# Two unused tiles between the front tiles of a two-layer streaming encoder

## The diff under test

Two tiles that nothing reads or writes are declared: one of 64 bytes per partition before `front`, one of 224 bytes per partition as `front`'s last tile. No instruction changes.

```diff
+        sb("below_front", [P, 16])
         front = ExitStack()
         xhat = sb("xhat", [P, NT, D], F32, front)
         xR = sb("xR", [P, KB, T], F32, front)
         xT_hi = sb("xT_hi", [P, KB, T], FR, front)
...
         pv = sb("pv", [P, H * DV], F32, front)
         att = sb("att", [P, NT, H, CH], F32, front)
         S = sb("S", [P, len(CHUNKS) + 1, 2, DV], F32, front)
+        sb("above_S", [P, 56], F32, front)
         mix = ExitStack()
```

## The computation

```python
def hybrid_layer(x, pos, ...):
    xn = rmsnorm(x, g_mix)
    qa, ka, va, ga, ra, bb, cb, hb, qc, kc, vc = split_cols(xn @ w_in)
    ...   # gated linear attention | short gated conv | differential attention
    x = x + jnp.concatenate([y_a, y_b, y_c], axis=-1) @ w_out
    x = x + ffn(rmsnorm(x, g_ffn))

def swiglu(x, wg, wu, wd):                      # layer 0, D_FF = 2816
    return (jax.nn.silu(x @ wg) * (x @ wu)) @ wd

def moe_ffn(x, w_r, wg, wu, wd):                # layer 1, 8 experts, D_FF_E = 3584
    ...
    for e in range(N_EXPERTS):
        h = jax.nn.silu(xt @ wg[e]) * (xt @ wu[e])
        y = y + gates[:, e:e + 1] * jnp.dot(h, wd[e])
```

## Where the time went without the edit

| What | Before |
| --- | --- |
| time, median (lowest to highest) of 3 runs | 1604.88 us (1604.26 to 1605.59) |
| the profiled execution: its time, its span | 1603.52 us, 1601.5 us |
| busy share of the span: TensorE, VectorE, ScalarE, GpSimd | 97%, 77%, 63%, 15% |
| share of the chain that ended last: TensorE, VectorE, ScalarE, DMA | 85%, 6%, 4%, 2% |
| share of that chain on line 1890 (mixer and dense feed-forward) | 25% |
| 128x320 matmuls with `xT`, `hT`, `y` streamed | 3 x 752, 3 x 176, 3 x 128 |
| 128x512 matmuls of the experts | 3 x 896 and 3 x 448 |
| mean granted TensorE clock | 0.983 |

### Profiler output for the unedited kernel

One profiled execution on the slowest core, in us unless ns is written; L12 is line 12 of the kernel. 1 busy time (PEld: TensorE's weight loads), 2 busy tenths in 40 slices (PEclk: granted clock), 3 DMA queues, 4 the chain that ended last, 5 costly groups with the idle time before them and its releaser, 6 DMA issues.

```text
span 1601.5 us, 21624 instructions
## 1 busy us (share of the span) xinstructions
PE 1546.6 (97%) x8425; PEld 1352.3 (84%) x8425; DVE 1237.5 (77%) x1243; ACT 1002.0 (63%) x1083; POOL 236.8 (15%) x277
## 2 busy tenths in 40 slices
PE   7989899999998999999999999999999999999996
PEld 5978899999997888888888888888888888888885
DVE  4866566663467665898898898898898898898894
ACT  4554433333446445777777777777777777777774
POOL 4802320000151134211001001002002002002000
PEclk8999999999999996999999999999999999999998
DMA  6432544454334257999999999999999999999992
GB/s 174 135 105 80 109 149 142 144 177 152 119 119 131 67 120 250 331 371 374 398 365 369 391 376 364 394 370 371 386 370 374 386 368 373 392 364 365 399 361 85
DMA packets 159029, 435.12 MB, mean 272 GB/s; under 512 B 12296, under 2 KB 66388, under 8 KB 144593
## 3 DMA queue, kind: packets, MB, share of 16 engines
q1 hardware_dynamic: 150708, 420.40, 72.7%
q0 software_dynamic: 5968, 9.93, 2.4%
q10 hardware_dynamic: 2252, 3.41, 0.7%
HBM read 428.09 MB, written 13.34 MB: 276 GB/s over the span
## 4 chain that ended last, share of the span: by engine, by line
PE 85%; DVE 6%; ACT 4%; DMA 2%; issue 1%; POOL 1%; ACTq 0%; POOLq 0%; DVEq 0%
PE bank L1890 25%; PE bank L2343 13%; PE bank L2345 13%; PE bank L2350 13%; PE bank L2356 6%; PE bank L2359 6%; PE bank L2365 6%; DVE cut_lo L1284 2%; ACT cut_hi L883 2%; PE bank L2374 2%; PE bank L1893 1%; DMA ring<-ffn_w_up 1%; ACT pe L982 1%; DMA ring<-w_in 1%; POOL acc L673 1%
## 5 line engine op out<-in xcount | busy, mean ns | idle before, releaser
L1720 DVE TENSOR_TENSOR split_lo<-raw,split_hi 128x2048 fp32r<-128x2048 f32 x336 | 764.3, 2293 | 104.9 <-ACT split_hi L1149 104.2
L1149 ACT CAST split_hi<-raw 128x2048 fp32r<-128x2048 f32 x336 | 640.9, 1912 | 229.3 <-PE bank L2350 149.5
L2343 PE MATMUL bank<-split_hi,xgT_hi 128*128 128x512 f32 x896 | 292.4, 396 | 0.0
L2345 PE MATMUL bank<-split_hi,xgT_lo 128*128 128x512 f32 x896 | 287.5, 390 | 0.0
L1284 DVE TENSOR_TENSOR cut_lo<-ring,cut_hi 128x1024 fp32r<-128x1024 f32 x124 | 154.3, 1246 | 139.3 <-ACT cut_hi L883 139.1
L1890 PE MATMUL bank<-xT_hi,cut_hi 128*128 128x320 f32 x752 | 241.5, 321 | 6.7 <-DVE cut_lo L1284 3.2
L883 ACT CAST cut_hi<-ring 128x1024 fp32r<-128x1024 f32 x124 | 129.7, 1048 | 176.1 <-PE bank L1890 168.3
L2350 PE MATMUL bank<-split_lo,xgT_hi 128*128 128x512 f32 x896 | 239.8, 389 | 0.0
L1890 PE MATMUL bank<-xT_lo,cut_hi 128*128 128x320 f32 x752 | 234.0, 311 | 0.0
L1890 PE MATMUL bank<-xT_hi,cut_lo 128*128 128x320 f32 x752 | 233.9, 311 | 0.0
L2345 PEld LDWEIGHTS bank<-split_hi,xgT_lo 128*128 128x128 f32 x896 | 168.8, 188 | 35.3
(11 more groups left out here) (287 smaller groups left out, 1731.5 us busy)
## 6 DMA issues: line engine op xcount, KB each, us to landing
raw<-moe_w_gate SPq DMA_DIRECT2D x112, 1024.0 KB, 8.1
raw<-moe_w_up SPq DMA_DIRECT2D x112, 1024.0 KB, 7.8
raw<-moe_w_down SPq DMA_DIRECT2D x112, 1024.0 KB, 7.4
ring<-w_in SPq DMA_DIRECT2D x15, 1024.0 KB, 5.5
ring<-ffn_w_gate SPq DMA_DIRECT2D x11, 1024.0 KB, 5.6
ring<-ffn_w_up SPq DMA_DIRECT2D x11, 1024.0 KB, 5.4
ring<-ffn_w_down SPq DMA_DIRECT2D x10, 1024.0 KB, 5.1
ring<-w_out SPq DMA_DIRECT2D x8, 1024.0 KB, 5.0
```

Of the source, the lines that this page charges most:

```text
L1149: return nc.scalar.copy(split_hi[:, i % SR, :], raw_piece(i)).then_inc(hi_ready, 1)
L1720: V.tensor_tensor(split_lo[:, i % SR, :], raw_piece(i), split_hi[:, i % SR, :].bitcast(F32), ALU.subtract).then_inc(lo_ready, 1)
L2343: TE.matmul(o, xgT_hi[:, kk, :], hi[:, w * k + 512 * c:w * k + 512 * c + 512], start=kk == 0, stop=False)
L2345: TE.matmul(o, xgT_lo[:, kk, :], hi[:, w * k + 512 * c:w * k + 512 * c + 512], start=False, stop=False)
```

## Forecast, written ahead of the run

TensorE was taken to set the pace in the dense feed-forward and stretches of the mixer. Gate and up 3.1 to 3.9 us, down 2.3 to 2.9, mixer 3.1 to 3.9: about 9.5 us saved, giving 1595.5 us, between 1587 and 1604.5.

## Timing with the edit

About level: a run takes 0.17% more time than it did.

The changed kernel takes 1606.87 us, the median of 12 runs, against 1604.67 us for 12 runs of the kernel before. The ratio is 1.0017, with a 95% interval from 1.0009 to 1.0024: a loss of about 2.7 us by the ratio, 1.4 to 3.9 by its interval, 2.2 by the medians. The prediction was 1595.5 us.

The account below looks back on a forecast made before the run.

Parts of the forecast that it names:

- The prediction's setting: Dense feed-forward of layer 0: TensorE matmuls without a gap, 168 in 24.92 us; mixer: on the chain between short waits.
- The step that failed: Dense feed-forward: xT triples take 0.4356 us, hT 0.4400; if xT_lo at distance 0 is the reason, it saves about 4.4 ns.
- The two figures beside that comparison: Rounding of starts leaves 3 to 6 ns; chain gives 148.3 ns a matmul for hT, 148.2 for y, 146.3 for xT.
- The terms of the sum: Gate and up 3.1 to 3.9 us, down 2.3 to 2.9, mixer 3.1 to 3.9, experts nothing; together about 9.5 us.
- Down and `y`: Down: 528 matmuls save 2.3 to 2.9 us; mixer: 384 with y share 5.2 to 6.5 us with xT_hi, 60% counted.
- `xT_hi` was to give: Gate and up: 704 matmuls save 3.1 to 3.9 us; mixer: 800 share 5.2 to 6.5 us with y, 60% counted.
- Counting nothing for the experts: Experts: streamed and stationary tiles keep their distance, so no gain or loss; a 512-column matmul takes 0.23 us.
- The way to a slower end: Experts: place itself matters, not distance; 4,032 matmuls losing 2 ns cost 8 us, 5 ns gives about 1615 us; slower 0.09.
- the opposite sign: Experts: the same rule of bare place with the other sign, matmuls gaining instead of losing, would give about 1585 us.

## Afterwards

### Why the prediction was wrong

The prediction's setting held: TensorE sets the pace in the dense feed-forward and in stretches of the mixer, and the place of the streamed tiles does change what a matmul costs there. (Place means here the start of a tile, counted from the start of the weights `cut_hi`, modulo 256 bytes.) It forecast 1595.5 us, faster by about 9.5 us; the kernel became slower, 1606.87 against 1604.67 us, ratio 1.0017 (1.0009 to 1.0024).

**The step that failed** is the reading of one comparison. Triples of matmuls (high by high, high by low, low by high) that stream `xT` took 435.6 ns over nine of them and those that stream `hT` 440.0. Of `xT`, the low part stood at a whole multiple of 256 bytes from the weights; of `hT`, neither part did. The prediction took alignment for the reason ("if the aligned tile is the reason, it saves about 4.4 ns") and extrapolated it to all tiles. The same two numbers fit another reading as well: in `xT` the high and the low part stood at different places (192 and 0), in `hT` at the same place (224 and 224). After the change all parts stand at 0, and every triple of the dense feed-forward takes 440.0 ns, `xT`'s too.

The two figures beside that comparison carried less than they were taken for. Starts rounded to 10 ns leave room for 2.2 to 6.7 ns a triple, not 3 to 6, and over the whole gate and up stage the difference was 3.3 ns (436.7 against 440.0). And the coarse figures of the chain, 148.3 ns a matmul for `hT` against 146.3 for `xT`, don't compare like with like: after the change both cost 440.0 ns a triple, and the chain still gives 24.92 us / 168 = 148.3 and 3.52 us / 24 = 146.7.

**The main cause of the measured loss** is that the change moved `xT_hi` to the place, modulo 256 bytes, where `xT_lo` already was. Before, the triple of each second row of `xT` was cheaper by 7 to 8 ns (432.9 against 440.5 ns a triple); afterwards none was. All kernels of this study with the two parts at the same place modulo 256 bytes show it, whether both stand at 0 or at 192 from the weights: with the piece of 1,224 matmuls on the chain at 179.77 us in three of three, against 178.71 us in four of four that kept `xT`'s old distances. With `xT_hi`, `y` and `hT` at the changed kernel's places, and the experts' tiles at their old place, the time was 1.0010 of before (1.0000 to 1.0019); with `xT_lo` alone moved to the place of `xT_hi` it was 1.0011 (0.9998 to 1.0023); with `xT_hi` and the experts back, and only `y` and `hT` aligned, it was 0.9998 (0.9987 to 1.0008).

**The size** fits within the interval, but only half of it is seen on the chain. 352 triples of gate and up lose 3.3 ns each (436.7 to 440.0), 1.2 us; the piece of the chain holds about 320 of them and shows 1.06. In the mixers 400 triples lose about 2.3 ns (437.2 to 439.5 there), 0.9 us if all of it counts. Together that is at most 2.0 to 2.1 us, against 2.2 us between the medians and 2.7 (1.4 to 3.9) by the ratio. Not all of it does count: of the 0.5 us that would fall to layer 1, its mixer shows about 0.15, compared among kernels with the same pattern of the clock (171.3 against 171.1 us, and 172.0 against 171.9). The profiled pair is 5.2 us apart, and the rest of that is not read as an effect. A part goes with the granted TensorE clock, which fell to 0.50 (1.2 GHz) for short stretches at different places in each profile. In the changed kernel there were four between 80 and 204 us, in the one before none there. In the mixer of layer 1 both had two, of which these are the first, with the stretch ahead of each (columns: start and end, us, busy us of TensorE matmuls, its weight loads, VectorE, ScalarE and GpSimd, granted clock, DMA share, GB/s; before, then after):

```profile
510.00:521.60 11.60, 10.31 (x98) 8.82 (x98) 6.54 (x14) 5.89 (x19) 0.00 (x0) 1.00 0.31 93
521.60:525.00 3.40, 3.40 (x15) 3.40 (x14) 1.38 (x2) 2.11 (x6) 0.00 (x0) 0.50 0.00 0
```

```profile
520.00:530.80 10.80, 8.01 (x67) 6.40 (x65) 6.17 (x16) 3.51 (x11) 0.00 (x0) 1.00 0.18 49
530.80:534.20 3.40, 3.40 (x15) 3.40 (x14) 1.17 (x2) 2.84 (x8) 0.00 (x0) 0.50 0.03 7
```

That mixer, from the last down matmul to the last of the output projection, took 171.1 to 171.3 us in the four kernels whose clock stayed at 1.00 in it, and 171.9 (two), 172.0 and, in the changed kernel, 173.4 us in the four with two such falls. What makes the last 1.4 us of the 173.4 is not known.

**The terms of the sum.** Down and `y`, 912 matmuls, were to give 4.4 to 5.5 ns each: they gave nothing, 24.92 us for 168 matmuls of down before and after. `xT_hi` was to give 4.4 to 5.5 ns for each of its matmuls, two in a triple: instead the triple lost 3.3 ns, about 1.1 ns for each of its three. Counting nothing for the experts agrees with four matmuls in 0.91 or 0.92 us before and after; in the profiled pair the stage is 1.1 us longer (952.7 to 953.8 us), against 952.4 to 953.1 us in the six other kernels, one of which, with all tiles moved by 64 bytes, has the experts' tiles at the same new addresses (953.1 us, time 0.9991 of before, 0.9979 to 1.0002). Whether the shift of 64 bytes costs a few tenths of a microsecond there stays open; it wasn't tried alone.

**The way to a slower end** that the prediction named, expert matmuls that lose by their bare place, is not what happened. (Its price of 1585 us for the opposite sign doesn't follow from its own figures: 2 and 5 ns for 4,032 matmuls, taken off 1595.5, are about 1587 and 1575 us.) Bare place doesn't count for `xT` either: with every tile moved by 64 bytes, `xT_hi` at exactly the changed kernel's address, the piece on the chain took 178.71 us as before and the time was 0.9991 of before (0.9979 to 1.0002). For placement against the weights, the Trainium skill, TensorE: Matmul & The Clock Gate, section "Step-by-step: what each phase is for", says that TensorE reads the streamed operand and the weights through two separate ports, so that loading the next weights takes no bandwidth from the running matmul. With both parts at one place the traces are in line with that, 440.0 or 440.1 ns a triple at distance 0, 192 and 224 alike; none of them shows what the load itself costs, since every matmul here has its own. But with the parts apart the distance to the weights does matter: the discount came in odd rows with the high part at 192 and the low part at 0 (436.7 ns on average), and in all rows with them at 0 and 64 (433.7).

**What stays open** is the mechanism behind the discount. Parts at different places are needed for `xT`, but not enough: `hT` and `y` with their parts 192 bytes apart modulo 256 stayed at 440.0 and 440.3 ns, and differ from `xT` in their distance to the weights, in the accumulators and in how many triples in succession use one row.

### What to carry to other kernels

An address rule that is read from two groups has to be checked against every difference between them, and not only the one that the change is about: here "one part is aligned" and "the two parts stand apart" gave the same numbers and opposite forecasts. The trace before held a second hint at no cost, the distances between starts in nanoseconds by row: the cheap matmuls came in every second row, though `xT_lo`, the tile that was called aligned, stands at a whole multiple of 256 bytes in every row. And an effect of placement is small: 1 to 2 ns of 147 for each matmul, 2 us of 1,605, so the effect of a filler is better read from the stage's time on the chain, where it shows to 0.01 us, than from the kernel's, which scatters by 2 us and more.

### What the runs showed of the hardware

- Where high and low part stand at one place modulo 256 bytes, a 320-column fp32r matmul follows the one before it at 146.7 ns at the full clock, and a 512-column one in the experts at 227 ns: 80 ns for 192 columns more, 0.417 ns a column, which is one column in each period of 2.4 GHz. At that rate 320 columns are 133.3 ns, so 13.3 ns of each distance don't go with the columns.
- With `xT_hi` at 192 and `xT_lo` at 0 bytes from the weights it is 145.6 ns on average over all rows, and shorter in odd rows only (144.3 against 146.8); with them at 0 and 64 (modulo 256) it is 144.6 ns in all rows. The shortest mean distance of one position is 140.3 ns, there, after a matmul of `xT_hi` with `cut_lo`. The kernel with that placement took 1603.64 us, beside 1604.87 us of before on the same chip, but its ratio, 0.9996 (0.9986 to 1.0007), doesn't tell it from no change.
- The time of the gate and up stage is reproduced closely between kernels: from the first gate matmul to the first down matmul 158.84 to 158.87 us in four kernels with `xT`'s old distances, 159.96 or 159.97 in the three with both parts at one place. The eighth, with both `xT` tiles moved by 64, took 159.41, though its matmuls are the cheapest. The granted clock was 0.50 (1.2 GHz) from 207.3 to 210.7 us, after 7.3 us at 1.00 in which TensorE was busy for 5.97. That fell into a stretch in which matmuls are the chain, and 60 of them took 10.41 us; in the kernel before, at the full clock, they took 8.79. In the changed kernel such a fall came earlier, from 199.7 to 203.1 us, where the chain ran over VectorE and ScalarE and then over GpSimd, and its stage was no longer for it. The pieces of the chain, before and both moved by 64:

```profile
207.79 8.79 PE bank L1890 x60
```

```profile
206.54 10.41 PE bank L1893 x60
```

- The time of the whole kernel varied from 1603.9 to 1611.5 us between 35 runs of the same kernel before.
